# SSD scans of a hybrid diffusion step: ScalarE builds the first stream's dt masks in slots 0 and 3 of the group's own window instead of slots 12 and 13 of the window ahead

## The chip, the cores and the metric

One core of one Trainium2 chip runs the whole kernel. The time is device microseconds (us) of one execution. The engines are named as the profile names them: PE (TensorE, matmuls; PEld is its weight load), DVE (VectorE), ACT (ScalarE), POOL (GpSimd) and SP (SyncE, which only issues DMAs here). They run side by side, each through its own list of instructions in order, and meet only at semaphores.

## The reference, cut to what matters

One trunk layer over two streams of 128 tokens: stream 0 is the prompt, stream 1 the noisy sample. One wide input projection feeds an attention branch and a Mamba-2 (SSD) branch; then come output projections and an expert mixer. The change touches the SSD scan only. Each of 8 groups holds 8 heads, and with one chunk of 128 tokens the scan of one group, direction and stream is

```
acs    = cumsum(dt * a)                                # per head, along the tokens
lmat   = where(lower, exp(acs[l] - acs[s]), 0)         # 128 x 128 decays
cb     = einsum('ln,sn->ls', c, b)                     # shared by the 8 heads of a group
y_diag = einsum('ls,rls,srp->lrp', cb, lmat, x * dt)   # r: the 8 heads
y_off  = einsum('ln,rpn,rl->lrp', c, start_state, exp(acs))
y      = (y_fwd + y_bwd + d * x) * silu(z)             # then a group RMS norm
```

Both directions are summed into one 128 x 128 matrix per head, and the factor dt, which differs between the directions, is multiplied in as a matrix of its own: the upper triangle times the forward dt plus the lower triangle times the backward dt.

## The kernel before

**The spine.** The weights arrive as 1 MB tiles in one fixed order. A tile is used in two halves, and a half is the unit of time of the program. For each half ACT rounds the weights to w_hi (line 775), DVE computes the remainder w_lo (line 1209), and PE multiplies with both (24 matmuls at line 1804, or 12 at line 1790). w_hi and w_lo have four buffers, so ACT may start on a half when PE has finished the half four before it. Each engine's list runs over the halves: first the split of half n, then the side work of half n - 3 (ACT and DVE), or the matmuls and then the side work of the same half (PE).

**Windows and slots.** The projections "xs" and "z" of group w make a window w of 16 halves, numbered as slots 0 to 15 (xs is 0 to 7, z is 8 to 15). Gates 0 and 1, eight halves each, are window 8. In window w the scan of group g = w - 1 runs as side work, a step in each slot, while window w's own xs is convolved for the next scan. The function scan(g, t, w) of each engine says which step stands in which slot t.

**The steps that matter here**, for group g and stream s:
- POOL `masked(g, s)` (line 627): four products write m_hi and m_lo, single buffers, from triangles and the decays.
- PE `segments(g, s)` (line 1919, slots 0 and 6): eight matmuls turn m_hi and m_lo into the exponents. It waits for ssd_m, which the last of the four products raises.
- ACT `decays` (line 844, slots 1 and 7): exp of them into decay_s.
- ACT `dt_masked(g, s, d)` (line 858): eight ACTIVATEs, one a head, write the triangle times dt, into dt_mix (d = 0) or dt_low (d = 1). Both are single buffers; so it waits until DVE has used the matrix of the stream before (ssd_mix) and POOL has added it (ssd_dm).
- POOL `dt_masked` (line 634): waits for ACT's second eight (ssd_dt), then adds dt_low to dt_mix.
- DVE `mix` (lines 1360 and 1364, slots 6 and 11): decay_s times cb, then times dt_mix.
- PE `products` (line 1957, slots 8 and 13), DVE `combine` (lines 1390 and 1392, slots 9 and 14), ACT `norm` (lines 873 to 881, slots 10 and 15), PE `turn_result`, ACT `result_hi` and DVE `result_lo` finish y; POOL `save_y` (lines 643, 644) writes it out with two DMAs.

ACT's slot 15 is its fullest: result_hi, norm with two table loads, and the SiLU of z (line 1015) with another.

**POOL's list** fixes what stands behind what. It is written out by hand, and the change doesn't touch it:

```
masked(0, 0)
dt_masked(0, 0)
for g in range(GROUPS):
    masked(g, 1)
    if g:
        save_y(g - 1, 1)
    if g + 1 < GROUPS:
        load_state(g + 1)
    dt_masked(g, 1)
    if g + 1 < GROUPS:
        masked(g + 1, 0)
        dt_masked(g + 1, 0)
    save_y(g, 0)
```

Of the kernel before, what the change touches and what calls it, by code (L numbers as in the profile page):

```python
# [22 lines left out]
GROUPS = 8  # L23
# [178 lines left out]
def program(nc, a, o):  # L202

    ctx = ExitStack()
    with ctx:
# [558 lines left out]
        def _(act):  # L764
# [62 lines left out]
            def conv_act(n, out):  # L827
                act.wait_ge(conv_done, n + 1)
                act.activation(out, conv[:], ACT.Silu).then_inc(conv_silu, 1)
# [6 lines left out]
            def decays(g, s):  # L836
                act.wait_ge(ssd_seg, 2 * g + s + 1)
                if g:
                    act.wait_ge(ssd_y, 2 * g - 1 + s)
                elif s == 0:  # L840
                    for n in range(2):
                        act.wait_ge(na_saved[n], 32 * (NA_HEADS // 2))
                for n in range(2):
                    ins = act.activation(decay_s[:, s, 4 * n:4 * n + 4].rearrange("p a b -> p (a b)"),
                                         psum[4 + n][:], ACT.Exp)
                ins.then_inc(ssd_exp, 1)

            def dt_masked(g, s, d):
                u = 2 * g + s
                if u == 0 and d == 0:  # L850
                    act.wait_ge(dt_ready, 4)
                    act.wait_ge(dt_exp, 4)
                if u:
                    act.wait_ge(ssd_mix, u)
                    act.wait_ge(ssd_dm, u)
                for h in range(HPG):
                    col = g * HPG + h
                    ins = act.activation((dt_mix, dt_low)[d][:, h], (up_eq, low_eq)[d][:], ACT.Copy,
                                         scale=dt_t[:, s, d, col:col + 1])
                ins.then_inc(ssd_dt, 1)  # L860

            def turned_xs(g, s):
                act.wait_ge(conv_turn, 2 * g + s + 1)
                if g:
                    act.wait_ge(ssd_y, 2 * g)
                    act.wait_ge(ssd_xdec, g)
                    act.wait_ge(ssd_yw, 2 * g)
                act.activation(xs_t[:, s], psum[6][:], ACT.Copy).then_inc(turn_copied, 1)

            def norm(g, s):  # L870
                u = 2 * g + s
                act.wait_ge(ssd_yw, u + 1)
                act.activation(sq_j[:], y_w[:, s], ACT.Square, accum_out=small[:, 8 + s:9 + s]).then_inc(ssd_rms, 1)
                act.wait_ge(ssd_rms, 3 * u + 1)
                act.activation(small[:, 10 + s:11 + s], small[:, 8 + s:9 + s], ACT.Ln, bias=EPS, scale=1.0 / CH) \
                    .then_inc(ssd_rms, 1)
                act.wait_ge(ssd_rms, 3 * u + 2)
                act.activation(small[:, 10 + s:11 + s], small[:, 10 + s:11 + s], ACT.Exp, scale=-0.5) \
                    .then_inc(ssd_rms, 1)
                act.wait_ge(ssd_rms, 3 * u + 3)  # L880
                act.activation(y_w[:, s], y_w[:, s], ACT.Copy, scale=small[:, 10 + s:11 + s]).then_inc(ssd_yn, 1)

            def result_hi(g, s):
                u = 2 * g + s
                act.wait_ge(ssd_yt, u + 1)
                if g:
                    act.wait_ge(y_saved[s], 32 * g)
                for b in range(4):
                    ins = act.activation(y_hi_e[:, s, b], psum[7][:, b * P:(b + 1) * P], ACT.Copy,
                                         scale=par_f[:, 1, 96 + 4 * g + b:97 + 4 * g + b])  # L890
                ins.then_inc(ssd_yhi, 1)
# [4 lines left out]
            def final_states(g):  # L896
                act.wait_ge(ssd_f, g + 1)
                if g:
                    act.wait_ge(st_saved, 32 * g)
                for d in range(2):  # L900
                    ins = act.activation(st_out[:, d].rearrange("p a b -> p (a b)"), psum[4 + d][:], ACT.Copy)
                ins.then_inc(ssd_stc, 1)
                act.wait_ge(ssd_stc, g + 1)
                for d in range(2):
                    act.dma_start(final[d][:, g], st_out[:, d]).then_inc(st_saved, 16)

            def scan(g, t, w):
                if 0 <= g:
                    if t == 1:
                        decays(g, 0)  # L910
                    elif t == 2:
                        turned_xs(g, 0)
                        if g:
                            result_hi(g - 1, 1)
                    elif t == 4:
                        turned_xs(g, 1)
                    elif t == 7:
                        decays(g, 1)
                        dt_masked(g, 1, 0)
                    elif t == 8:  # L920
                        dt_masked(g, 1, 1)
                    elif t == 10:
                        norm(g, 0)
                    elif t == 11:
                        final_states(g)
                    elif t == 15:
                        result_hi(g, 0)
                        norm(g, 1)
                if t in (12, 13) and w < GROUPS:
                    dt_masked(w, 0, t - 12)  # L930
                if t == 14 and w < GROUPS:
                    conv_act(4 + w, conv[:])

            def side(n):
# [11 lines left out]
                if place_ is not None:  # L946
                    scan(place_[0] - 1, place_[1], place_[0])
# [1344 lines left out]
```

## Time and profile before

| | before |
|---|---|
| median of 3 runs | 3034.08 us (3024.64 to 3039.05) |
| the profiled execution: time, span | 3034.46 us, 3032.5 us |
| PE, DVE, ACT, POOL busy, share of the span | 77%, 71%, 44%, 40% |
| mean granted TensorE clock | 0.863 |

The profile shows one execution. The scans lie between about 610 and 1150 us of it. A row of the timeline gives the start in us, the duration in us, the engine, the line, and how many equal instructions in a row were merged (x8). A row of the chain gives the start, the duration, and the engine and line that the end of the span was waiting for then. The granted clock is 1.00 when TensorE runs at 2.4 GHz and 0.50 when it runs at 1.2 GHz.

### The profile page before, as it was taken

Reading aid. Unit: us, or ns where it says so; the run is one execution under the profiler, and the core shown is the slowest. Engines: PE = TensorE matmul, PEld = TensorE weight load, DVE = VectorE, ACT = ScalarE, POOL = GpSimd, SP = SyncE. Lnnn points to the kernel's source line nnn. Section 1 sums busy time; section 2 is a strip of 40 time slices with the busy share of each in tenths; the row PEclk is TensorE's granted clock in tenths of the full one; section 3 lists DMA queues with packets and bytes.
Section 4 is the critical chain, followed back from the end, with each engine's and each line's share of the span. In section 5 each row is a group of like instructions: output and inputs, shape, how many; then the busy total and the mean of one; then the engine's idle time right before and its main releaser. Section 6 shows DMA issues by size and latency. Waiting matters only on the chain.

```text
span 3032.5 us, 39136 instructions
## 1 busy us (share of the span) xinstructions
PE 2334.6 (77%) x15054; PEld 2064.2 (68%) x15054; DVE 2151.0 (71%) x2801; ACT 1348.9 (44%) x2326; POOL 1199.8 (40%) x793
## 2 busy tenths in 40 slices
PE   6799999999999999999999860000233429999997
PEld 2578889988888898999997860000132328888886
DVE  1344445877777763444454599999999989999997
ACT  1233334567667773433334320000598924444443
POOL 0000000134333420000000567667688856767773
PEclk8899999999999999999999985555555559999999
DMA  9888786544444449876554369999999978999996
GB/s 378 340 304 295 292 288 225 188 160 160 175 171 156 159 174 360 333 261 236 202 195 169 128 236 422 396 368 357 404 421 421 421 275 301 361 375 372 355 384 237
DMA packets 152796, 868.48 MB, mean 286 GB/s; under 512 B 18865, under 2 KB 31169, under 8 KB 74705
## 3 DMA queue, kind: packets, MB, share of 16 engines
q1 hardware_dynamic: 68578, 449.03, 40.1%
q0 software_dynamic: 73872, 406.08, 34.6%
q10 hardware_dynamic: 10160, 10.88, 1.0%
q8 instruction: 119, 1.95, 0.3%
q14 instruction: 67, 0.55, 0.1%
HBM read 836.81 MB, written 27.39 MB: 285 GB/s over the span
## 4 chain that ended last, share of the span: by engine, by line
PE 48%; DVE 22%; POOL 8%; DMA 8%; issue 8%; ACT 5%; ACTq 0%; DVEq 0%; SPq 0%; POOLq 0%
PE bank L1804 29%; DVE u_ring L1663 8%; POOL u_ring L730 8%; PE bank L1790 8%; PE bank L2204 4%; DMA v_got<-in_v_rest,expert 4%; PE bank L1829 3%; DVE w_lo L1209 2%; DMA raw<-in_tiles 2%; DVE peer_g L1704 2%; DMA u_ring<-in_peer_u,expert 1%; ACT w_hi L775 1%; DVE conv L1323 1%; DVE c_lo L1717 1%; PE bank L2179 1%
## 5 line engine op out<-in xcount | busy, mean ns | idle before, releaser
L1209 DVE TENSOR_TENSOR w_lo<-raw,w_hi 128x1024 fp32r<-128x1024 f32 x450 | 594.3, 1334 | 580.9 <-ACT w_hi L775 575.2
L775 ACT ACTIVATE w_hi<-raw 128x1024 fp32r<-128x1024 f32 x482 | 501.7, 1056 | 586.4 <-PE bank L1804 355.5
L1804 PE MATMUL bank<-h_lo,w_hi 128*128 128x256 f32 x2048 | 599.5, 293 | 38.5 <-DVE w_lo L1209 29.5
L1804 PE MATMUL bank<-h_hi,w_hi 128*128 128x256 f32 x2048 | 588.2, 287 | 0.0
L1804 PE MATMUL bank<-h_hi,w_lo 128*128 128x256 f32 x2048 | 588.2, 287 | 0.0
L730 POOL DMA_INDIRECT u_ring<-in_peer_u,expert x256 | 508.1, 1985 | 166.7 <-DVE act_p L1663 85.1
L1804 PEld LDWEIGHTS bank<-h_lo,w_hi 128*128 128x128 f32 x2048 | 400.7, 196 | 82.3 <-DVE w_lo L1209 41.8
L1663 DVE CUSTOM_DVE_ANT_0 u_ring<-u_ring,h_t 128x2048 f32<-128x2048 f32 x192 | 430.7, 2289 | 9.5 <-DMA u_ring<-in_peer_u,expert 8.2
L737 POOL DMA_INDIRECT v_got<-in_v_rest,expert x256 | 360.7, 1409 | 176.1 <-DVE peer_g L1704 133.0
L1804 PEld LDWEIGHTS bank<-h_hi,w_lo 128*128 128x128 f32 x2048 | 401.4, 196 | 0.9
L1804 PEld LDWEIGHTS bank<-h_hi,w_hi 128*128 128x128 f32 x2048 | 401.0, 196 | 0.0
L2204 PE MATMUL bank<-v_hi,c_lo 128*128 128x440 f32 x768 | 287.8, 375 | 13.4 <-DVE c_lo L1717 13.1
L1097 ACT ACTIVATE v_hi<-v_raw 128x1320 fp32r<-128x1320 f32 x128 | 167.6, 1309 | 284.8 <-DMA v_raw<-in_v_dense 237.1
L2204 PE MATMUL bank<-v_lo,c_hi 128*128 128x440 f32 x768 | 280.3, 365 | 0.0
L2204 PE MATMUL bank<-v_hi,c_hi 128*128 128x440 f32 x768 | 280.1, 365 | 0.0
L2138 PE MATMUL bank<-ident,keyf 128*128 128x128 f32 x2 | 0.7, 432 | 357.5 <-DVE coef_p L1668 357.5
L1704 DVE SCALAR_TENSOR_TENSOR peer_g<-v_got,coef_p,peer_g 128x728 f32<-128x728 f32 x254 | 247.5, 975 | 32.3 <-DMA v_got<-in_v_rest,expert 21.1
L2179 PE MATMUL bank<-hot_a,hot_b 128*128 128x128 f32 x512 | 127.6, 431 | 170.1 <-ACT hot_a L1131 158.5
L2138 PEld LDWEIGHTS bank<-ident,keyf 128*128 128x128 f32 x2 | 0.3, 206 | 357.6 <-issue 357.6
L2179 PEld LDWEIGHTS bank<-hot_a,hot_b 128*128 128x128 f32 x512 | 110.7, 320 | 187.1 <-ACT hot_a L1131 172.6
L1711 DVE TENSOR_TENSOR v_lo<-v_raw,v_hi 128x1320 fp32r<-128x1320 f32 x128 | 195.5, 1527 | 8.5 <-ACT v_hi L1097 8.5
L2204 PEld LDWEIGHTS bank<-v_hi,c_lo 128*128 128x128 f32 x768 | 145.5, 189 | 47.8 <-issue 22.3
(318 smaller groups left out, 4765.5 us busy)
## 6 DMA issues: line engine op xcount, KB each, us to landing
raw<-in_tiles SPq DMA_DIRECT2D x337, 1024.0 KB, 5.3
v_raw<-in_v_dense SPq DMA_DIRECT2D x128, 660.0 KB, 7.1
s_t<-in_states POOLq DMA_DIRECT2D x8, 512.0 KB, 6.5
y_hi_rows<-y_hi_e POOLq DMA_DIRECT2D x16, 256.0 KB, 3.0
y_lo_rows<-y_lo_e POOLq DMA_DIRECT2D x16, 256.0 KB, 3.8
gate_rows<-gate_buf ACTq DMA_DIRECT2D x8, 512.0 KB, 6.2
y_hi<-y_hi_rows POOLq DMA_DIRECT2D x8, 512.0 KB, 8.2
y_lo<-y_lo_rows POOLq DMA_DIRECT2D x8, 512.0 KB, 4.0
```

The costliest lines, as they stand in the source:

```text
L730: pool.indirect_dma_start(u_ring[U_SLOT[e]], None, a["peer_u"][0], bass.IndirectOffsetOnAxis(ap=row_no, axis=0)).then_inc(u_in[U_SLOT[e]], 16)
L737: pool.indirect_dma_start(v_got[n][:], None, a["v_rest"], bass.IndirectOffsetOnAxis(ap=expert[:, s, k:k + 1], axis=0)).then_inc(v_in[n], 16)
L775: act.activation(w_hi[:, i % RING], raw[:, slot % SLOTS, (n % 2) * 2 * CH:(n % 2 + 1) * 2 * CH], ACT.Copy) \
L1097: act.activation(v_hi[i % DENSE][:], v_raw[i % TABLE][:], ACT.Copy).then_inc(v_hi_done, 1)
L1209: dve.tensor_tensor(w_lo[:, i % RING], raw[:, n // 2 % SLOTS, (n % 2) * 2 * CH:(n % 2 + 1) * 2 * CH], w_hi[:, i % RING].bitcast(F32), ALU. ...
L1663: dve.tensor_tensor_reduce(out=u, in0=u, in1=h, scale=1.0, scalar=0.0, op0=ALU.mult, op1=ALU.add, accum_out=act_p[:, s, k:k + 1]).then_inc ...
L1704: dve.scalar_tensor_tensor(out=peer_g[:, s], in0=v_got[n][:], scalar=coef_p[:, s, k:k + 1], in1=peer_g[:, s], op0=ALU.mult, op1=ALU.add).t ...
L1711: dve.tensor_tensor(v_lo[i % DENSE][:], v_raw[i % TABLE][:], v_hi[i % DENSE][:].bitcast(F32), ALU.subtract) \
L1790: ins = pe.matmul(bank[s][:, 0:width], x[:, k, t], w[:, col], start=k == 0 and m == 0, stop=k == last and m == 2)
L1804: ins = pe.matmul(spot if x.shape[1] == KT else spot.rearrange("p (s t) -> p s t", s=NS), w[:, col], moving, start=start and k == 0 and m ...
L2179: ins = pe.matmul(spot, hot_b[:, q % 2, n], hot_a[:, q % 2, n], start=True, stop=True)
L2204: ins = pe.matmul(psum[3 * s + n][:, 0:V_N], c_[i % DENSE][:, s], v_[i % DENSE][:, col], start=i == 0 and m == 0, stop=i == N_KEYS - 1 and ...
```

## The change

ACT's eight-fold ACTIVATEs of `dt_masked(g, 0, 0)` and `dt_masked(g, 0, 1)` move by four and six slots: from slots 12 and 13 of the window ahead (where they were written as `dt_masked(w, 0, ...)` with w = g + 1 in that window's naming) to slots 0 and 3 of the window in which group g is scanned. Their number, their operands and their waits are the same. For group 0 they move from window 0 into window 1. The second stream's (`dt_masked(g, 1, ...)`, slots 7 and 8) stay.

```
@@ -926,8 +926,8 @@
                     elif t == 15:
                         result_hi(g, 0)
                         norm(g, 1)
-                if t in (12, 13) and w < GROUPS:
-                    dt_masked(w, 0, t - 12)
+                if t in (0, 3) and g >= 0:
+                    dt_masked(g, 0, t // 3)
                 if t == 14 and w < GROUPS:
                     conv_act(4 + w, conv[:])
```

On ACT, the end of a window: behind the two DMAs that save the final states (slot 11) come the splits of slots 15, 0 and 1 of the spine (w_hi), and then the SiLU of the convolution (slot 14).

```order
-L775 ACTIVATE w_hi<-raw 128x1024
-L858 ACTIVATE dt_mix<-up_eq,dt_t 128x128 x8
-L775 ACTIVATE w_hi<-raw 128x1024
-L858 ACTIVATE dt_low<-low_eq,dt_t 128x128 x8
-L775 ACTIVATE w_hi<-raw 128x1024
+L775 ACTIVATE w_hi<-raw 128x1024 x3
 L829 ACT_TABLE_LOAD
 L829 ACTIVATE conv<-conv 128x1024
```

The sixteen ACTIVATEs are gone from there, and three splits follow one another.

On ACT, the start of the next window, behind the SiLU of z (slot 15): the splits of slots 3 and 4, the decays of slot 1, the splits of slots 5 and 6.

```order
 L1015 ACTIVATE z_g<-bank 128x512 x2
-L775 ACTIVATE w_hi<-raw 128x1024 x2
+L775 ACTIVATE w_hi<-raw 128x1024
+L858 ACTIVATE dt_mix<-up_eq,dt_t 128x128 x8
+L775 ACTIVATE w_hi<-raw 128x1024
 L844 ACT_TABLE_LOAD
 L844 ACTIVATE decay_s<-bank 128x512 x2
```

```order
 L868 ACTIVATE xs_t<-bank 128x512
 L889 ACTIVATE y_hi_e<-bank,par_f 128x128 x4
-L775 ACTIVATE w_hi<-raw 128x1024 x2
+L775 ACTIVATE w_hi<-raw 128x1024
+L858 ACTIVATE dt_low<-low_eq,dt_t 128x128 x8
+L775 ACTIVATE w_hi<-raw 128x1024
 L868 ACTIVATE xs_t<-bank 128x512
```

The first eight now stand between the splits of slots 3 and 4, the second eight between those of slots 6 and 7.

POOL's rows are the same in both kernels. From the first stream's addition of one group to the second stream's of the same group they read, with the semaphores that each waits for:

```order
L634 TENSOR_TENSOR dt_mix<-dt_mix,dt_low 128x1024 [waits ssd_dt]
L643 DMA y_hi_rows<-y_hi_e 128x512 [waits ssd_ylo]
L644 DMA y_lo_rows<-y_lo_e 128x512
L627 TENSOR_TENSOR m_hi<-up_eq,da_hi 128x1024 [waits ssd_seg]
L627 TENSOR_TENSOR m_hi<-low_eq,da_hi 128x1024
L627 TENSOR_TENSOR m_lo<-up_eq,da_lo 128x1024
L627 TENSOR_TENSOR m_lo<-low_eq,da_lo 128x1024
L643 DMA y_hi_rows<-y_hi_e 128x512 [waits ssd_ylo]
L644 DMA y_lo_rows<-y_lo_e 128x512
L639 DMA s_t<-in_states 128x1024 [waits ssd_w]
L634 TENSOR_TENSOR dt_mix<-dt_mix,dt_low 128x1024 [waits ssd_dt]
```

What is moved is when the first of these rows may run: its ssd_dt comes from ACT's slot 3, where it came from slot 13.

## Rows read from the trace of the kernel before

**Rows 1.** Waits, 610 to 1150 us: who, for whom, total, times, longest.
```profile
PE bank L1804 <- DVE w_lo L1209: 24.5, 8, 3.4
ACT dt_mix L858 <- DVE decay_s L1364: 14.3, 7, 2.1
```

**Rows 2.** The chain that ended last, between 600 and 1160 us.
```profile
648.11 1.84 PE bank L1919 x8
...
889.59 5.49 PE bank L1804 x24
...
906.59 1.84 PE bank L1919 x8
908.43 2.87 PE bank L1804 x24
...
1101.17 1.84 PE bank L1919 x8
```

**Rows 3.** Windows: PE, PEld, DVE, ACT, POOL busy, granted clock, DMA share, GB/s.
```profile
889.50:895.00 5.50, 5.41 (x25) 5.41 (x26) 4.57 (x8) 2.77 (x7) 0.14 (x1) 0.50 0.77 284
```

**Rows 4.** Timeline of ACT, end of window 4 and start of window 5.
```profile
866.75 2.45 ACT L858 ACTIVATE dt_mix<-up_eq,dt_t 128x128 f32<-128x128 f32 x8 [2.06 <-DVE decay_s L1364]
869.11 1.04 ACT L775 ACTIVATE w_hi<-raw 128x1024 fp32r<-128x1024 f32 x1
870.06 2.44 ACT L858 ACTIVATE dt_low<-low_eq,dt_t 128x128 f32<-128x128 f32 x8
...
877.67 0.64 ACT L873 ACTIVATE sq_j<-y_w 128x512 f32<-128x512 f32 x1
...
884.47 2.00 ACT L775 ACTIVATE w_hi<-raw 128x1024 fp32r<-128x1024 f32 x2
886.49 1.28 ACT L844 ACT_TABLE_LOAD   x1
...
891.17 1.10 ACT L775 ACTIVATE w_hi<-raw 128x1024 fp32r<-128x1024 f32 x1
```

**Rows 5.** Timeline of DVE, the same stretch.
```profile
848.05 1.23 DVE L1209 TENSOR_TENSOR w_lo<-raw,w_hi 128x1024 fp32r<-128x1024 f32 x1 [1.52 <-ACT w_hi L775]
...
870.52 1.23 DVE L1209 TENSOR_TENSOR w_lo<-raw,w_hi 128x1024 fp32r<-128x1024 f32 x1
...
875.99 0.68 DVE L1390 TENSOR_TENSOR y_w<-y_w,bank 128x512 f32<-128x512 f32 x1
876.69 0.69 DVE L1392 TENSOR_TENSOR y_w<-y_w,z_g 128x512 f32<-128x512 f32 x1
...
885.56 6.24 DVE L1209 TENSOR_TENSOR w_lo<-raw,w_hi 128x1024 fp32r<-128x1024 f32 x3 [6.00 <-ACT w_hi L775]
...
912.92 1.22 DVE L1209 TENSOR_TENSOR w_lo<-raw,w_hi 128x1024 fp32r<-128x1024 f32 x1 [1.52 <-ACT w_hi L775]
```

**Rows 6.** Timeline of POOL, the same stretch.
```profile
872.57 2.41 POOL L634 TENSOR_TENSOR dt_mix<-dt_mix,dt_low 128x1024 f32<-128x1024 f32 x1 [9.96 <-ACT dt_low L858]
879.86 0.58 POOL L643 DMA_DIRECT2D y_hi_rows<-y_hi_e  x1 [4.88 <-DVE y_lo_e L1397]
...
880.99 1.91 POOL L627 TENSOR_TENSOR m_hi<-up_eq,da_hi 128x1024 fp32r<-128x1024 f32 x1
...
886.56 1.89 POOL L627 TENSOR_TENSOR m_lo<-low_eq,da_lo 128x1024 fp32r<-128x1024 f32 x1
...
917.62 2.87 POOL L627 TENSOR_TENSOR m_hi<-up_eq,da_hi 128x1024 fp32r<-128x1024 f32 x1
...
924.61 2.88 POOL L627 TENSOR_TENSOR m_lo<-low_eq,da_lo 128x1024 fp32r<-128x1024 f32 x1
```

**Rows 7.** The chain again: the delaying remainder, and one later case.
```profile
885.56 3.98 DVE w_lo L1209
...
950.44 3.98 DVE w_lo L1209
```

**Rows 8.** Timeline of ACT in window 1: the split of slot 6.
```profile
634.09 1.06 ACT L775 ACTIVATE w_hi<-raw 128x1024 fp32r<-128x1024 f32 x1 [1.83 <-PE bank L1804]
```

More of the change, by code:

```diff
@@ L928, in scan @@
                         norm(g, 1)
-                if t in (12, 13) and w < GROUPS:
-                    dt_masked(w, 0, t - 12)
+                if t in (0, 3) and g >= 0:
+                    dt_masked(g, 0, t // 3)
                 if t == 14 and w < GROUPS:
```

## The prediction

> **What bounds the kernel now.** I began with the waits of the stretch in which the scans run, and looked at what PE waits for, since everything there is paced by its matmuls. PE waits eight times for w_lo, 24.5 us in all and 3.4 us at most, and ACT waits seven times for DVE before it can write dt_mix, 14.3 us [rows 1]. Seven of PE's eight waits are the large ones, one at the start of each of windows 2 to 8, before slot 3. The chain that ended last shows the price: the 24 matmuls behind the wait take 5.49 us, where an ordinary half takes 2.87 [rows 2]. The windows view says why: the granted clock is 0.50 between 889.5 and 895 us, the 1.2 GHz level [rows 3], right behind an idle stretch. So one late w_lo costs 3.4 + 2.6 = 6.0 us, and seven cost 42 us, 1.4% of the kernel. That is what can be won here.
>
> Next, why it is late. On ACT the chain goes through slots 12 to 15: dt_mix at 866.75, a split, dt_low until 872.50, then the sum of squares at 877.67, and only at 884.47 the split that PE needs [rows 4]. Then DVE takes 3.98 us for that w_lo instead of 1.23 [rows 5, 7]. POOL's view explains this: its four mask products run back to back from 880.99 to 886.56 + 1.89 = 888.45, and w_lo ends 1.1 us behind the last of them [rows 6]. A DVE operation with two SBUF inputs and a POOL product don't run together in this trace; the later one waits.
>
> The Trainium skill, SBUF — State Buffer, "Who interferes with whom", says the same: the two share a port pair, as an exclusive lock held for a whole instruction, and issue order decides who blocks. The trace agrees on the exclusion, but here w_lo waited through the end of two products, not one. By the page's rule alone the wait would be at most one product's 1.89 us.
>
> **What the change takes away.** In slots 12 and 13, 16 ACTIVATEs, 2.36 + 2.44 us, and the 2.06 us that ACT waited for DVE [rows 4]. The splits of slots 0 and 1 then come as early as PE allows. DVE is now the one behind: it does the w_lo of slot 0 until 871.75, that of slot 1 until 872.9, and combines the second stream until 874.3 instead of 877.38 [rows 5]. So ACT's slot 15 begins 3.3 us earlier, and the split for slot 3 comes at 881.1. POOL's products no longer stand in the way of its w_lo, since POOL now waits before them (below). That w_lo is done by 882.4, well before PE needs it at 886.2 (889.59 less the 3.4 us). The old wait is gone in every window.
>
> **What it adds, and who is queued behind.** The same 16 ACTIVATEs stand in slots 0 and 3, behind ACT's fullest slot. No split is late for them: the one for slot 4 comes at about 884.4, and PE wants it after 889, when slot 3 is through (886.2 + 2.87). But POOL's addition waits for the second eight, and in POOL's list the four products of masked(g, 1) stand behind this addition and behind the two DMAs of save_y. For these products PE waits in segments(g, 1), behind slot 6. Before, they were done at 888.45 and wanted at 906.59: 18 us of cover [rows 2, 6]. This cover is what is spent. So I follow the new loop once round, from one segments(g, 1) to the next:
> - PE's segments start at 906.59; then decays, dt_mix of the second stream and a split on ACT, and DVE starts the w_lo of slot 11 at 912.92 [rows 2, 5]: 6.33 us.
> - DVE is busy from there with hardly a pause: a window earlier from 848.05 to 871.75, then the w_lo of slot 1 (1.13 us: three take 6.24, the first 3.98 of them) and the combination, 0.68 + 0.69 and a gap of 0.02 [rows 5, 7]: 26.2 us.
> - ACT from the sum of squares to the split of slot 3, 877.67 to 884.47: 6.80. That split 0.95, dt_mix 2.36, the split of slot 4 1.06, decays to the split of slot 6 886.49 to 891.17, 4.68, that split 0.95, dt_low 2.44 [rows 4]: 19.24 us. In all of it ACT finds its inputs ready: PE has finished slot 2 by 886.2 and the last split starts later than that.
> - POOL: addition 2.41, two DMAs 1.13 (879.86 to 880.99) [rows 6], and some 0.3 us of handing over along the loop: 3.8 us.
> - The four products: 7.46 us when DVE leaves them alone (880.99 to 888.45), 9.87 us when it doesn't (917.62 to 927.49) [rows 6].
>
> That is 55.6 + 7.46 = 63.0, or 55.6 + 9.87 = 65.4 us. PE by itself needs less: between 648.11 and 1101.17 lie seven loops, 453.1 us, 64.7 each, and without its 6.0 us 58.9 or a little less [rows 2]. So PE now waits behind slot 6, for 4 to 7 us. This is at least as long as the 3.4 us that brought the clock down, so I charge the slow clock again: segments takes 1.84 us more at half the rate, and ACT's decays hang on it; the next half ends 2.6 us later, of which ACT's split sees about 2.2. In the loop that is 0 to 2.2 us; I take 2.0, near the upper end, since the row shows a whole half at the low clock.
>
> The Trainium skill, TensorE: Matmul & The Clock Gate, "HAM oscillation — how this bites in real kernels", has a loop in which such a fall is paid again in each round; by it the full price would be paid each time. The trace agrees in its seven repeated waits.
>
> For the products I take 9.87. In the 8 us in question DVE has the w_lo of slots 8 and 9, the last sum of from_states and the first mix to do, all with two SBUF inputs, so it resembles the busy case more than the idle one.
>
> **The sum.** First segments(0, 1): ACT's split of slot 6 starts at 634.09 [rows 8], so dt_low ends at 637.5, the addition at 640.0, and without DMAs in between (group 0 has none) the products at 647.5 to 649.9, where PE arrives at 648.11: +1.5 us. Then one loop without a slow start, 65.4, and six of 67.4: 469.8 against 453.1, +16.7. Behind the last segments the slow clock once more, +2.6. Together +21 us. The profiled execution took 3034.46, which gives 3055; it lies 0.4 us above the median of the runs, which doesn't matter. What measurement can tell from no change is about 0.5%, 15 us.
>
> **Rivals.**
> - *POOL wins the port* (0.18). The products take 7.46 us, as they did when w_lo waited through two of them [rows 6, 7]. The loop is 65.0 with the slow clock: six of 65.0 and one of 63.0 less 453.1, and 2.6 at the end: +2.5 us, 3037. It would be no change: one wait of PE has moved from slot 3 to slot 6. Against it: DVE is idle in that row before its w_lo comes, and here it has work queued. With a slow clock that costs less than 2.0 the time ends up here too, or some us below.
> - *Faster: the masks come in time* (0.14). If PE finds m_lo ready behind slot 6, the loop is PE's 58.9 and all 42 us are won: 2992. For that my loop must be 4 us too long even at its short end, so that ACT or DVE starts at least so much earlier somewhere. The point that decides is the last product against PE's arrival. A part of this is possible; with products of 7.46 us and no fall of the clock the loop is 63.0, the gain 12 us at most. What speaks for it is that my loop is worked out from an ordering in which ACT was late, and DVE's part may shrink when its splits come early.
> - *More* (0.12). DVE and POOL block each other in both directions, so that all four products take 2.88 us as some do [rows 6], 11.5 in all. The loop is 69.1: +11 us on top, 3066.
>
> The forecast itself has 0.56. Range: 2992 lies outside. From the partial gain of the second rival to the last one: 3026 to 3066. The likeliest case's own is 3046 to 3064. Chances: faster by over 0.5% 0.12, within 0.5% 0.22, slower 0.66.
>
> **What would show it.** In the trace of the changed kernel ACT no longer waits for decay_s before dt_mix; PE's wait for w_lo before slot 3 is gone and the w_lo there takes 1.2 us; instead PE waits at line 1919 for POOL's m_lo, seven times, 4 to 7 us, with the clock at 0.50 behind it; the segments of slot 6 are 65 to 68 us apart; POOL is nearly continuous from dt_mix through the fourth product. I am wrong if PE's wait at line 1919 is under 2 us, or if the clock doesn't fall there, or if a wait for w_lo stays.

## The result: 12 us slower, and where they are

Over 12 executions each, the changed kernel takes 3044.72 us in the median, the kernel before 3032.45. The ratio is 1.0041, with a 95% interval of 1.0027 to 1.0054: slower by 0.3 to 0.5%. The forecast was 3055, in a range of 3026 to 3066. The direction and the place are right; the size was +21 us by the forecast and is +12. It lies inside the 0.5% band that I gave 0.22, and not in the "over 0.5%" that I gave 0.66; and it lies 1 us below the 3046 to 3064 that I gave the likeliest case for its own.

The profiled execution has a span of 3042.9 us, 10.4 more than before. First the waits of the scans, changed kernel, 610 to 1170 us, to be held against [rows 1]:

```profile
ACT decay_s L844 <- PE bank L1919: 51.0, 8, 7.0
PEld bank L1919 <- POOL m_lo L627: 34.5, 8, 4.5
PE bank L1919 <- POOL m_lo L627: 32.8, 8, 4.3
PE bank L1957 <- DVE decay_s L1364: 6.8, 7, 1.4
ACT dt_mix L858 <- DVE decay_s L1364: 6.8, 7, 1.4
PE bank L1804 <- DVE w_lo L1209: 0.8, 1, 0.8
```

PE's 24.5 us for w_lo have become 0.8, and in their place stand 32.8 us for POOL's m_lo. The chain that ended last, where it passes through POOL, segments and one sum on DVE:

```profile
625.92 1.84 PE bank L1919 x8
...
639.91 5.14 POOL m_hi L627 x2
645.05 5.68 POOL m_lo L627 x2
650.78 2.11 PE bank L1919 x8
...
702.91 2.40 POOL dt_mix L634
706.40 3.76 POOL m_hi L627 x2
710.16 3.70 POOL m_lo L627 x2
713.91 3.23 PE bank L1919 x8
...
773.43 6.66 DVE y_w L1353
...
839.09 6.66 DVE y_w L1353
...
904.75 6.65 DVE y_w L1353
...
1107.90 3.78 PE bank L1919 x8
```

Read it from group to group. segments(0, 1) begins at 650.78, where it was 648.11: +2.7 us. From there to segments(7, 1) at 1107.90 are 457.1 us, before 453.1 [rows 2]: +4.1. From there to the end of the span +3.7. Together 10.4. Of this the last 3.7 can't be put down to the change: in the twelve profiled executions of this document that stretch lies between 1926 and 1939 us, one execution for each kernel. So seven full loops cost only 4 us; a loop in the middle of the scans takes 65.67 us, before 64.87. In three of the seven loops (those that end at 779.58, 845.23 and 910.88) the chain goes past POOL's products and PE's segments, through DVE's sum at line 1353: two paths take nearly the same time there.

One of these three windows on the engines of the loop. ACT from the norm of slot 15 to dt_low in slot 3, and POOL from its addition on:

```profile
880.59 0.63 ACT L873 ACTIVATE sq_j<-y_w 128x512 f32<-128x512 f32 x1 [0.45 <-DVE y_w L1392]
...
887.39 1.06 ACT L775 ACTIVATE w_hi<-raw 128x1024 fp32r<-128x1024 f32 x1
888.33 2.44 ACT L858 ACTIVATE dt_mix<-up_eq,dt_t 128x128 f32<-128x128 f32 x8
...
897.38 2.47 ACT L858 ACTIVATE dt_low<-low_eq,dt_t 128x128 f32<-128x128 f32 x8
```

```profile
899.92 2.40 POOL L634 TENSOR_TENSOR dt_mix<-dt_mix,dt_low 128x1024 f32<-128x1024 f32 x1 [30.96 <-ACT dt_low L858]
902.25 0.58 POOL L643 DMA_DIRECT2D y_hi_rows<-y_hi_e  x1
902.83 0.54 POOL L644 DMA_DIRECT2D y_lo_rows<-y_lo_e  x1
903.38 1.91 POOL L627 TENSOR_TENSOR m_hi<-up_eq,da_hi 128x1024 fp32r<-128x1024 f32 x1
905.24 1.90 POOL L627 TENSOR_TENSOR m_hi<-low_eq,da_hi 128x1024 fp32r<-128x1024 f32 x1
907.09 1.89 POOL L627 TENSOR_TENSOR m_lo<-up_eq,da_lo 128x1024 fp32r<-128x1024 f32 x1
908.94 1.89 POOL L627 TENSOR_TENSOR m_lo<-low_eq,da_lo 128x1024 fp32r<-128x1024 f32 x1
```

And DVE beside it, with PE's segments behind (timeline of PE):

```profile
904.75 6.63 DVE L1353 TENSOR_TENSOR y_w<-y_w,y_t 128x512 f32<-128x512 f32 x1
911.42 1.22 DVE L1209 TENSOR_TENSOR w_lo<-raw,w_hi 128x1024 fp32r<-128x1024 f32 x1
...
915.28 1.23 DVE L1364 TENSOR_TENSOR decay_s<-decay_s,dt_mix 128x1024 f32<-128x1024 f32 x1
...
920.04 1.23 DVE L1209 TENSOR_TENSOR w_lo<-raw,w_hi 128x1024 fp32r<-128x1024 f32 x1 [0.59 <-DVE y_w L1381]
```

```profile
910.88 0.79 PE L1919 MATMUL bank<-m_lo,low_r 128*128 128x512 f32 x1 [4.28 <-POOL m_lo L627]
```

The reader should see two things. POOL's four products run without a pause in 7.45 us, so DVE never got between them. And DVE's sum at line 1353, 0.69 us of work, takes 6.63 us: it waits until the last product is through. It does so in all seven windows behind the first segments (6.63 to 6.67 us). The windows view of the segments shows the clock at 1.2 GHz (granted 0.50):

```profile
910.50:914.70 4.20, 3.82 (x10) 3.04 (x11) 4.17 (x5) 0.00 (x0) 1.92 (x4) 0.50 0.62 183
```

### The profile page after: what moved, and what is told of

The parts are those of the page before. It is cut to its first block, busy times and chain, and to the rows that moved or that the text cites. A ratio compares the mean times of both kernels' runs of the same rounds, so it can differ in the third digit from the quotient of the medians.

```text
span 3042.9 us, 39136 instructions
## 1 busy us (share of the span) xinstructions
PE 2330.2 (77%) x15054; PEld 2058.2 (68%) x15054; DVE 2176.5 (72%) x2801; ACT 1348.4 (44%) x2326; POOL 1200.8 (39%) x793
## 4 chain that ended last, share of the span: by engine, by line
PE 46%; DVE 22%; POOL 10%; DMA 9%; issue 8%; ACT 5%; DVEq 0%; ACTq 0%; SPq 0%; POOLq 0%
PE bank L1804 25%; PE bank L1790 9%; DVE u_ring L1663 8%; POOL u_ring L730 8%; PE bank L2204 6%; DMA raw<-in_tiles 3%; DMA v_got<-in_v_rest,expert 3%; PE bank L1829 2%; DVE peer_g L1704 2%; DVE w_lo L1209 2%; DMA u_ring<-in_peer_u,expert 2%; ACT w_hi L775 1%; DVE conv L1323 1%; ACT dt_mix L858 1%; DVE c_lo L1717 1%
## 5 line engine op out<-in xcount | busy, mean ns | idle before, releaser
L1209 DVE TENSOR_TENSOR w_lo<-raw,w_hi 128x1024 fp32r<-128x1024 f32 x450 | 577.2, 1295 | 565.4 <-ACT w_hi L775 552.8
L1804 PE MATMUL bank<-h_lo,w_hi 128*128 128x256 f32 x2048 | 593.3, 290 | 12.8 <-DVE h_lo L1255 7.8
L1704 DVE SCALAR_TENSOR_TENSOR peer_g<-v_got,coef_p,peer_g 128x728 f32<-128x728 f32 x254 | 247.4, 974 | 30.5 <-DMA v_got<-in_v_rest,expert 19.3
```

The lines of the kernel that those rows point to most:

```text
L1209: dve.tensor_tensor(w_lo[:, i % RING], raw[:, n // 2 % SLOTS, (n % 2) * 2 * CH:(n % 2 + 1) * 2 * CH], w_hi[:, i % RING].bitcast(F32), ALU. ...
L1704: dve.scalar_tensor_tensor(out=peer_g[:, s], in0=v_got[n][:], scalar=coef_p[:, s, k:k + 1], in1=peer_g[:, s], op0=ALU.mult, op1=ALU.add).t ...
L1804: ins = pe.matmul(spot if x.shape[1] == KT else spot.rearrange("p (s t) -> p s t", s=NS), w[:, col], moving, start=start and k == 0 and m ...
```

## Experiments

All are compared with the kernel before, run on the same chip beside them; the changed kernel's own ratio is 1.0041. A loop is the time from one segments(g, 1) to the next in the profiled execution, read from PE's matmuls of line 1919 (a few lines later where an edit moves it). In before, changed, e4 and e7 the first loop is shorter than the column says (63.0 to 63.8 us). The kernel before had medians of 3029 to 3033 us in these comparisons, so a distance from the changed kernel comes out a little differently by medians and by ratios; where I give two numbers, they are by the one and by the other.

| run | median, us | ratio to before (95%) | loops, us |
|---|---|---|---|
| before | 3032.45 | 1 | 64.9 |
| changed | 3044.72 | 1.0041 (1.0027 to 1.0054) | 65.7 |
| e1_masks_first | 3002.93 | 0.9904 (0.9889 to 0.9919) | 58.6 to 62.9 |
| e2_low_in_slot1 | 3073.74 | 1.0136 (1.0119 to 1.0153) | 69.5 to 70.7 |
| e3_low_in_slot4 | 3056.29 | 1.0083 (1.0069 to 1.0098) | 66.2 to 66.9 |
| e4_filler_matmuls | 3061.87 | 1.0109 (1.0094 to 1.0125) | 68.2 |
| e5_products_one_by_one | 3055.58 | 1.0083 (1.0067 to 1.0099) | 65.6 to 67.9 |
| e6_before_masks_first | 3005.79 | 0.9928 (0.9913 to 0.9943) | 60.9 or 62.4 |
| e7_only_low_moved | 3038.78 | 1.0033 (1.0024 to 1.0042) | 64.4 or 65.6 |
| e8_saves_last | 3052.35 | 1.0077 (1.0062 to 1.0092) | 66.8 to 67.7 |
| e9_before_saves_last | 3007.63 | 0.9923 (0.9908 to 0.9938) | 60.9 or 62.4 |
| e10_low_moved_masks_first | 2989.17 | 0.9858 (0.9839 to 0.9877) | 58.5 |

### e1_masks_first

```
             masked(0, 0)
-            dt_masked(0, 0)
             for g in range(GROUPS):
                 masked(g, 1)
+                dt_masked(g, 0)
                 if g:
+                    save_y(g - 1, 0)
                     save_y(g - 1, 1)
...
                 if g + 1 < GROUPS:
                     masked(g + 1, 0)
-                    dt_masked(g + 1, 0)
-                save_y(g, 0)
+            save_y(GROUPS - 1, 0)
             save_y(GROUPS - 1, 1)
```

> The changed kernel, but POOL's list has masked(g, 1) ahead of dt_masked(g, 0) and of both save_y. My theory: PE's new wait at line 1919 is only the queue on POOL (addition, two DMAs, four products behind ACT's slot 3), so the wait at slot 6 is gone. The products then run right behind the segments of slot 0, and the w_lo of slot 3 has to wait for the port again, but ACT brings it 3.3 us earlier than before: PE waits about 2 us there instead of 3.4, so 7 loops of 61 to 63.5 us instead of 64.7: 8 to 27 us faster than the kernel before. Rival (ACT's own work is the loop, POOL only looks like it): the wait moves to another place and the time stays at that of the changed kernel, 12 us above before.

29 us faster than before, 2 more than the most that I expected, and 42 faster than the changed kernel. PE no longer waits at line 1919 at all, so that wait came from the products' place in POOL's queue. The rival is out. PE's waits before slot 3 are gone too, better than the 2 us that I expected there: its w_lo gets in between two products in this order. What is left in all loops but the first are 1.0 to 1.5 us at line 1957, where PE waits for DVE's mix of the second stream. Within 2 us of the end of three of these waits the granted clock fell to 0.50, and those are the long loops: 62.9, 61.3 and 60.7 us, where the others take 59.2 to 59.7.

### e2_low_in_slot1 and e3_low_in_slot4

```
-                if t in (0, 3) and g >= 0:
-                    dt_masked(g, 0, t // 3)
+                if t in (0, 1) and g >= 0:
+                    dt_masked(g, 0, (0, 1).index(t))
```

This is e2; e3 has 4 in the place of 1.

> The changed kernel with dt_low's eight ACTIVATEs in slot 1 instead of slot 3. My theory (the loop goes through ACT's slot 3 and POOL's list): dt_low ends 3.4 us earlier (a split, xs_t, y_hi_e and a split stand behind it now), the segments of slot 6 follow 3.4 us earlier in each of 7 loops, and where the clock then stays up another 2 us: 14 to 38 us faster than the changed kernel, 3006 to 3030. Rival (DVE, which waits 6.6 us for the port in each window, costs the time, not PE's wait for m_lo): DVE's wait is as long, so the time stays within 5 us of the changed kernel.

The opposite of what I expected: 29 us slower than the changed kernel, which neither the theory nor the rival allowed. The masks did come in time, and PE doesn't wait for them; but it now waits at line 1939 (products_bc of slot 4) for DVE's y_lo_e:

```profile
PE bank L1939 <- DVE y_lo_e L1397: 56.5, 7, 8.1
```

The reason is in DVE's timeline. Two remainders take 11.07 us where alone they take 2.4:

```profile
907.89 11.07 DVE L1209 TENSOR_TENSOR w_lo<-raw,w_hi 128x1024 fp32r<-128x1024 f32 x2 [4.45 <-ACT w_hi L775]
```

The second of them waits through all four products (8.59 us in all), and y_lo_e stands behind it on DVE. So the products' place on POOL decides not only when the masks are ready but which piece of DVE's work is held up; here it was y_lo_e, which PE needs in slot 4. The loop through ACT and POOL got shorter, and another one, through DVE and the port, took over.

> The changed kernel with dt_low in slot 4, one slot later. My theory: a split and xs_t, 1.4 us, come ahead of it on ACT, so each of the 7 loops and the first segments are 1.4 us longer: 11 us slower than the changed kernel, about 3056. Rival (DVE's port wait): the same time, within 3 us.

3056.29, where I expected 3056, but not in the way that I expected: the seven loops grew by 1.25 us on average (66.55 against 65.30) and the first segments, at 656.13, by 5.3 us. PE's wait for m_lo grows from 4.3 to 5.8 us. On DVE two operations now wait in each window, line 1353 (2.00 us) and a w_lo (9.03 us). The loops give 8.8 us, the first segments 5.3, and the stretch behind the last segments takes 1.9 back. The direction bears the theory out; that the sum of these parts meets the forecast is luck.

### e4_filler_matmuls

```
                 elif t == 6:
+                    pe.wait_ge(turn_copied, 2 * g + 2)
+                    for _ in range(16):
+                        pe.matmul(psum[6][:], low_r[:], h_hi[:, 0:2, :]..., start=True, stop=True)
                     segments(g, 1)
```

> The changed kernel with 16 extra matmuls of 512 columns (3.6 us, into a bank that the next products overwrite) on PE ahead of segments(g, 1), in the time in which PE only waits there. They change no result. My theory (the low clock behind the wait is on the loop): the granted clock stays at 1.00, segments takes 1.9 us instead of 3.2 to 3.8, the loop is 1.5 to 2 us shorter: 9 to 15 us faster than the changed kernel, near the kernel before. Rival (the clock's fall lies beside the loop, because ACT and DVE have slack behind the segments): the same time, or slower by up to 3 us where the filler outlasts the wait.

The filler did what it should: PE waits 0.1 us at line 1919 instead of 4.3, and segments takes 2.1 us instead of 3.8. The kernel is 17 to 21 us slower than the changed one all the same. From the start of segments to the end of DVE's mix of the first stream are 5.63 us in both kernels (910.88 to 916.51 in the changed one; here 918.48 to 924.11), and ACT's dt_mix waits for that mix. DVE is late because line 1353 waits for the port until half a microsecond behind the start of segments, in both. So the low clock at segments was covered by DVE's backlog. And PE, faster than DVE again, now waits at slot 13:

```profile
PE bank L1957 <- DVE decay_s L1364: 20.1, 8, 2.9
```

There the clock falls instead (the sixteen matmuls of line 1957 take 3.67 us, not 2.0). The half behind them ends later by this, ACT's next split waits for that half, and the norm stands behind the split: it begins 2.6 us behind DVE's combination (888.14 against 885.56), where in the changed kernel it follows at once. Hence 68.2 us a loop. What the filler would bring without the new wait at slot 13, this run can't say.

### e5_products_one_by_one

```
-                for m, da in ((m_hi, da_hi), (m_lo, da_lo)):
+                for n, (m, da) in enumerate(((m_hi, da_hi), (m_lo, da_lo))):
                     for d, mask in enumerate((up_eq, low_eq)):
+                        if s and (n or d):
+                            pool.wait_ge(bank_zero, 1 + 3 * g + 2 * n + d)
                         ins = pool.tensor_tensor(m[:, d], ...)
+                        if s and not (n and d):
+                            ins.then_inc(bank_zero, 1)
```

> The changed kernel, but each of the four POOL products of masked(g, 1) waits for a semaphore of the one before it. In the changed kernel DVE's last sum of from_states (line 1353) waits through all four, 6.6 us. Theory (POOL's next product is already in line when DVE arrives, and DVE's work behind this wait is on the loop, not the low clock): with a pause between the products DVE waits for one product at most (2.6 us for line 1353), the products stretch from 7.4 to 9.5 to 11 us, PE's wait at line 1919 grows to 6 or 7 us, but the products of slot 13 follow the segments by about 25.2 us as before the change, not by 27.9. The two nearly cancel: within 10 us of the changed kernel. Rival (DVE always yields to POOL): line 1353 still takes 6.6 us or more and the kernel is slower by the added handovers, 5 us.

The port part is as the theory says. DVE's and POOL's timelines of one window (DVE's line numbers are four higher here, 1357 is 1353, and POOL's two):

```profile
906.04 1.12 DVE L1357 TENSOR_TENSOR y_w<-y_w,y_t 128x512 f32<-128x512 f32 x1
907.20 2.80 DVE L1213 TENSOR_TENSOR w_lo<-raw,w_hi 128x1024 fp32r<-128x1024 f32 x1
...
910.26 2.58 DVE L1213 TENSOR_TENSOR w_lo<-raw,w_hi 128x1024 fp32r<-128x1024 f32 x1
912.76 2.91 DVE L1364 TENSOR_TENSOR decay_s<-decay_s,cb 128x1024 f32<-128x1024 f32 x1
```

```profile
904.70 1.91 POOL L629 TENSOR_TENSOR m_hi<-up_eq,da_hi 128x1024 fp32r<-128x1024 f32 x1
906.68 2.24 POOL L629 TENSOR_TENSOR m_hi<-low_eq,da_hi 128x1024 fp32r<-128x1024 f32 x1
909.00 2.76 POOL L629 TENSOR_TENSOR m_lo<-up_eq,da_lo 128x1024 fp32r<-128x1024 f32 x1
911.83 2.76 POOL L629 TENSOR_TENSOR m_lo<-low_eq,da_lo 128x1024 fp32r<-128x1024 f32 x1
```

DVE gets the port after each product, and the four take 9.89 us. The sum went worse than "nearly cancel": PE's wait is 6.8 us, the loops 67.1 on average, the time 11 to 13 us above the changed kernel. The products of slot 13 follow the segments by 26.7 us, 1.2 less than in the changed kernel (27.9), and not by the 25.2 that I expected. The forecast had 9.87 for the products, 67.4 for six of the loops and 3055 in all, where this kernel has 9.89, 67.1 and 3055.6: it is the case that I had priced.

### e6_before_masks_first and e9_before_saves_last

Both are the kernel before with another POOL list: e6 with that of e1, e9 with the order below. In both, save_y(g, 0) leaves the end of the loop, and save_y(GROUPS - 1, 0) stands behind it.

```
                 dt_masked(g, 0)
                 masked(g, 1)
                 if g:
                     save_y(g - 1, 0)
                     save_y(g - 1, 1)
```

> The kernel before (ACT in slots 12 and 13) with the POOL list of e1_masks_first: a control. Theory (the gain of e1_masks_first needs both the earlier ACT tail and the POOL order): w_hi of slot 3 is as late as before, PE's wait there stays 2 to 3.5 us, the time is 0 to 10 us below that of before. Rival (the POOL order alone made the gain): 20 us or more below before.

It is the rival that holds: 22 to 23 us faster than before with ACT untouched. I had priced the wait before slot 3 by itself and not by the clock behind it:

```profile
874.32 0.39 PE L1804 MATMUL bank<-h_lo,w_hi 128*128 128x256 f32 x1 [1.97 <-DVE w_lo L1209]
874.54 0.28 PE L1804 MATMUL bank<-h_hi,w_lo 128*128 128x256 f32 x1
```

PE waits 2.0 us instead of 3.4, and behind it the matmuls run at full speed at once, in four of seven windows (loops of 60.9 us; 62.4 where the clock did fall). 1.4 + 2.6 = 4.0 us is the whole difference to 64.9. Where the clock did fall, it cost 1.5 us here.

> The kernel before (ACT in slots 12 and 13), with POOL's order dt_masked(g, 0), masked(g, 1), then both save_y: only save_y(g - 1, 0) and its wait for DVE's y_lo_e have left the place ahead of the products. Theory (the gain of e6_before_masks_first is that the four products start when the segments of slot 0 are done, 1.4 us earlier than before, so that the w_lo of slot 3 gets the port 1.4 us earlier, PE waits 2.0 us instead of 3.4, and the clock no longer falls): loops of 61 to 62.4 us, 20 to 27 us faster than the kernel before, as e6_before_masks_first. Rival (it was the addition's place behind the products that helped): at the time of before.

3007.63, 23 to 26 us below before, with the same loops and the same 2.0 us at line 1804. So of e6's new order only one thing counts: save_y(g - 1, 0), with its wait for y_lo_e, no longer stands ahead of the products. The rival is out.

### e7_only_low_moved, e8_saves_last and e10_low_moved_masks_first

```
-                if t in (0, 3) and g >= 0:
-                    dt_masked(g, 0, t // 3)
+                if t == 12 and w < GROUPS:
+                    dt_masked(w, 0, 0)
+                if t == 3 and g >= 0:
+                    dt_masked(g, 0, 1)
```

This is e7; e10 adds e1's POOL list to it, and e8 is the changed kernel with e9's POOL list.

> The changed kernel, but dt_mix's eight stay in slot 12 and only dt_low's move to slot 3. Theory (ACT's work between the norm of slot 15 and dt_low is on the loop item by item): 2.4 us less in each of seven loops, 12 to 17 us faster than the changed kernel, so at about the time of before; less where DVE then meets POOL's products earlier and its remainders wait for all four, as in e2_low_in_slot1. Rival (POOL's list is the loop whatever ACT does ahead of it): the time of the changed kernel within 3 us.

1.0033, some 2 us below the changed kernel by the ratios and 6 by the medians. The 12 us or more that I predicted are out; the two intervals (1.0024 to 1.0042, and 1.0027 to 1.0054 for the changed kernel) overlap, so it isn't shown that this kernel is faster at all. PE's waits at line 1919 did fall, from 4.3 to 1.5 us in six of seven windows, but at slot 13 it waits 2.8 us for DVE in most, and the clock falls there, as in e4. Again DVE, behind the port, took the gain.

> The changed kernel with POOL's save_y(g - 1, 0) behind masked(g, 1) instead of ahead of it; dt_masked(g, 0) stays first. Theory: the two DMA issues, 1.1 us, leave each loop: 8 us faster than the changed kernel. In addition DVE's line 1353 now arrives while the second product runs and not the first, so its wait changes: 6.6 us at most 5.5, or about 1.3 if it gets in behind that product. In all 8 to 20 us faster. Rival (nothing of POOL's before the products matters, only DVE's wait does): within 3 us if DVE's wait stays.

Slower, 8 to 11 us above the changed kernel: a miss in sign. The products start 1.1 us earlier, but DVE now gets in behind each of them, and each is held up in turn:

```profile
902.64 2.89 POOL L627 TENSOR_TENSOR m_hi<-up_eq,da_hi 128x1024 fp32r<-128x1024 f32 x1
905.49 2.34 POOL L627 TENSOR_TENSOR m_hi<-low_eq,da_hi 128x1024 fp32r<-128x1024 f32 x1
907.80 2.87 POOL L627 TENSOR_TENSOR m_lo<-up_eq,da_lo 128x1024 fp32r<-128x1024 f32 x1
910.63 2.87 POOL L627 TENSOR_TENSOR m_lo<-low_eq,da_lo 128x1024 fp32r<-128x1024 f32 x1
```

10.9 us instead of 7.45, and PE waits 6.6. What I had seen for DVE (its wait gets shorter) is true; I left out that POOL, which is on the loop, pays for it. In this run the chain goes through POOL's products in all seven loops.

> POOL's list of e1_masks_first with ACT as in e7_only_low_moved: dt_mix in slot 12, dt_low in slot 3. Theory (with the masks off the loop PE is nearly the bound, 58.6 us a loop, and e1_masks_first loses only 1 to 4 us a loop): between 25 and 37 us faster than the kernel before, within 8 us of e1_masks_first. Rival (ACT's wait for DVE in slot 12 matters): slower than e1_masks_first by 10 us or more.

2989.17 us, 44 below the kernel before, and the fastest of all. The chain shows segments in a steady beat:

```profile
935.73 1.84 PE bank L1921 x8
...
994.28 1.84 PE bank L1921 x8
...
1052.83 1.84 PE bank L1921 x8
```

58.5 us a loop, always with the clock up in the scans: the 58.9 that the prediction gave PE by itself. It beats e1 by more than the 8 us that I allowed: DVE's mix for slot 13 delays PE by 0.4 us here, not by 1.0 to 1.5, which is 5.4 of the 11.7 us by which the seven loops are shorter; the other 6.3 are the clock, which fell within 2 us of the end of three of those waits in e1 and behind none here. That the shorter wait comes from dt_mix being out of slot 0, so that the splits behind it are earlier, is argued and not shown.

## Why the prediction was right, and where its size came from

**The old wait goes** (w_lo before slot 3): right. ACT's tail from the sum of squares to dt_low takes 19.26 us (880.59 to 899.85), against 19.24 in the sum; w_lo there takes 1.23 us; no wait is left. Three readings were off, and none is a term of the sum. The first of the seven old waits cost 4.8 us and not 6.0 (its 24 matmuls took 4.27), so all seven cost 40.8. The rows that I cite for a slot 15 that begins 3.3 us earlier give 3.1; and counted from the segments it came only 0.8 us earlier, since DVE was held back by the port. For the same reason ACT still waits for decay_s before dt_mix, seven times and 6.8 us in all, now for the second stream's, where I had said that it no longer would.

The Trainium skill, SBUF — State Buffer, "Who interferes with whom", has the exclusion as a lock that is held for a whole instruction. The trace agrees: line 1353 takes 6.63 us beside the products and 0.69 by its work. The section's "Issue order, not op shape, decides who blocks" does not hold for a run of products: see the last section.

**A new wait of PE at line 1919**: right. Seven of 4.3 us, with the clock at 0.50 behind within a microsecond; e1 shows that it is POOL's queue. The steps of the loop that I worked out from before and those measured:

| step of the loop | forecast, us | measured, us |
|---|---|---|
| segments to w_lo of slot 11 | 6.3 + 2.0 for the clock | 9.2 |
| w_lo of slot 11 to combine | 26.2 | 26.2 |
| norm to dt_low | 19.2 | 19.3 |
| POOL's addition and DMAs | 3.8 with handing over | 3.5 |
| the four products | 9.87 | 7.45 |
| loop | 67.4 | 65.7 |

**The step that was mis-sized is "For the products I take 9.87".** They took 7.45 in all seven loops, as in the rival "POOL wins the port" (0.18), which gave 65.0 a loop and 3037 in all. So in this term the rival came true and not my case. I chose by whether DVE had work queued. It had; but it arrived 1.3 to 1.4 us into the first product, and in none of the seven windows was it let in. e5 and e8, in which it is, show what my choice would have cost: 67.1 and 67.2 us a loop, 3055.6 and 3052.4 us.

**The clock's 2.0 us in the loop** came out by its size, not by its cause. segments does take 1.9 us more, but e4 gives them back and the 9.2 stay: DVE's backlog from the port, 6.6 us, sets the same time. Two causes lie side by side there, and the prediction had one. A 2.4 us shorter time for POOL was partly paid by DVE, 0.9 us of it in the table's first row. That DVE's path is as long as the other is shown by the chain, which takes it in three of seven loops here and in six of seven in e4.

**The ends.** First segments +2.7, forecast +1.5: the one place in this kernel where DVE did get in between the products of masked(g, 1), 10.8 us for the four. Behind the last segments +3.7, forecast +2.6, within what that stretch varies by. The whole: 2.7 + 4.1 + 3.7 against 1.5 + 16.7 + 2.6.

**How much of it was luck.** The measured time lies 8 us above the rival's 3037 and 10 below my 3055. With 7.45 us for the products the prediction's sum is the rival's, no change. That the kernel came out slower all the same is owed to 0.7 us in each of six loops, to the 2.7 us of the first segments, and to the end. So the direction was right in part by terms that I had not forecast by these sizes.

**The second rival's 42 us** were about right as the price of both waits: e10 wins 44. That these kernels, with the same work but for e4's filler, lie between 2989 and 3074 us shows how much hangs on what stands ahead of what on POOL.

## What to carry to other kernels

When work is moved on one engine, read what is queued behind its consumer on the next engine's in-order list; here four products that had 18 us of cover stood behind an addition that had become late. The order of two adjacent entries of POOL's list, with ACT's placement untouched, was worth 23 us (e9); products first and dt_low in slot 3 together were worth 44 (e10). A wait between two engines that exclude each other must be priced for both, since what one doesn't pay the other does, and a wait of PE by the clock that falls behind it: here a wait of 2.0 us cost nothing more in eight of fourteen cases and 1.5 us in the others, one of 3.4 us always 1.4 to 2.6 more.

## What the runs showed of the hardware that I had not expected

**DVE and POOL at the shared port.** The engines of this kernel don't meet only at semaphores, as I had written at the start: these two also hold each other up at the port. A DVE operation with two SBUF inputs waits either for one POOL product or for the whole run of them, and which of the two it is goes with its time of arrival. These are the arrivals during undisturbed products of 1.9 us, in the scans of all twelve kernels. At 0.1 to 0.7 us into a product that another follows DVE ran next, in all 92 cases (84 of them are one place, the same w_lo behind the third product of masked(g + 1, 0)); at 1.7 to 1.8 us too, in all 11; at 0.9 us (before, seven times) and at 1.3 to 1.4 us (the changed kernel, e4, e7, 21 times) it always waited until the last product was through. In e2 and e3 it waited through all four although it had arrived 0.05 and 0.5 us ahead of the first, while POOL was issuing DMAs; by the issue order in the section of the Trainium skill cited above (SBUF — State Buffer, "Who interferes with whom") it should have been first. The profile's times on POOL are rough, and 0.05 us may be within that. Where a product had itself been made to wait (2.2 to 2.9 us long), DVE always got in next; and in e5, with a semaphore between the products, at 1.3 to 1.4 us as well. That the next product is already in line when DVE comes would explain e5, but this is argued, not shown, and the arrivals ahead of the first product fit it badly. Since each kernel repeats its own few arrivals from window to window, these are few distinct cases; what decides stays open.

**The clock behind a wait of PE.** Behind waits of 3.4 us before slot 3 it fell in all seven windows of the kernel before, behind waits of 2.0 us at the same place in three of seven, in e6 and in e9 alike. Shorter waits came before a fall too: in e1 it fell within 2 us of the end of two of three waits of 1.5 us and one of three of 1.0. And the same wait of 2.7 us ahead of the first segments was followed by 0.50 in e7 and e8 (segments of 3.0 and 3.6 us) and by full speed in the changed kernel and e5 (2.1 us).
